# Stick-breaking attention weights from two sigmoids and a running product, transposed by TensorE

### What does this kernel compute?

```python
def _sb_block(q, k, v, bias, q_pos, k_pos):
    z = jnp.einsum('bqhd,bkhd->bhqk', q, k).astype(jnp.float32) * (HEAD_DIM ** -0.5)
    z = z + bias.astype(jnp.float32)[None, :, None, None]
    causal = k_pos[None, :] < q_pos[:, None]
    log_1m = jnp.where(causal, jax.nn.log_sigmoid(-z), 0.0)
    suffix = lax.cumsum(log_1m, axis=3, reverse=True) - log_1m
    att = jnp.where(causal, jnp.exp(jax.nn.log_sigmoid(z) + suffix), 0.0)
    return jnp.einsum('bhqk,bkhd->bqhd', att.astype(v.dtype), v)
```

### Which lines change?

The scores of the prompt are made with queries on the partitions and keys along the free axis. A pair is cut into three units (query tile 1; tile 3; tiles 0 and 2), 24 units in all. ScalarE takes sigmoid(-z) (`keep`) and sigmoid(z) (`take`) from PSUM; VectorE runs a product over `keep` from the last key to the first, in place, with `resets` starting it anew at a head or tile, and multiplies it with `take`; TensorE transposes the weights by 128x128 tiles, ScalarE copies them out of PSUM into the buffer of `keep`, and TensorE multiplies them with the values, now by 128 queries at a time. The cached keys of a sampled sequence are treated likewise, without the first transposition; its 8 new keys become a small step of their own for each sequence, whose product is handed on as the start value.

```diff
-            def suffix_part(j, i, low):
-
-                b0, part = 3 * j * 512, (sp_lo if low else sp_hi)[j]
-                pe.wait_ge(sp_lo_done if low else sp_hi_done, 2 * i + (j + 1))
-                for c in range(4):
-                    at, n = chunk_cols(c)
-                    pe.matmul(flat[:, b0 + at:b0 + at + n], lhsT=tri_r[:], rhs=part[:, at:at + n],
-                              start=False, stop=True, skip_group_check=True)
...
+            def turn(n):
+
+                pe.wait_ge(att_done, n + 1)
+                if n > 0:
+                    pe.wait_ge(w_done, n)
+                if n > len(TILES) and n % len(TILES) == 1:
+                    pe.wait_ge(new_w, n // len(TILES))
+                w = WIDTH[n % len(TILES)]
+                for j in range(2):
+                    for at in range(0, w, P):
+                        mm = pe.matmul(ps[:, T_BANK + j, at:at + P], lhsT=take[n % B_RING][:, j * w + at:j * w + at + P],
+                                       rhs=ident_f[:], is_transpose=True, start=True, stop=True, skip_group_check=True)
+                mm.then_inc(turned, 1)
...
+            def values(n):
...
+                for t, at in TILES[u]:
+                    for c in range(t + 1):
+                        for j in range(2):
+                            key = j * WIDTH[u] + at + c * P
+                            mm = pe.matmul(ps[HD * j:HD * j + HD, 6, t * P:(t + 1) * P],
+                                           lhsT=v_n[:, c, i * P + HD * j:i * P + HD * j + HD],
+                                           rhs=keep[n % A_RING][:, key:key + P], start=(c == 0), stop=(c == t),
+                                           skip_group_check=True)
...
-            def seq_suffix(i):
-                pe.wait_ge(seq_sp, i + 1)
-                pe.matmul(ps[:, 7, :], lhsT=tri_r[:].bitcast(F32), rhs=att_s[:], start=False, stop=True, skip_group_check=True)
-                pe.wait_ge(seq_later, PAGES * (i + 1))
-                mm = pe.matmul(ps[:, 7, :], lhsT=neg_ones_r[:].bitcast(F32), rhs=z_seq[:], start=False, stop=True,
-                               skip_group_check=True)
-                mm.then_inc(seq_suffixed, 1)
...
+            for s in range(NS - 1):
+                n = len(TILES) * (s + 1)
+                seq_scores(s)
+                values(n - 1)
+                scores(n + 2)
+                turn(n)
+                turn_new(s)
+                if n + 3 < UNITS:
+                    scores(n + 3)
+                new_scores(s + 1)
+                turn_seq(s)
+                values(n)
+                if n + 4 < UNITS:
+                    scores(n + 4)
+                seq_output(s)
+                turn(n + 1)
+                turn_output(s)
+                values(n + 1)
+                turn(n + 2)
...
+            def copy_weights(n):
+
+                w = WIDTH[n % len(TILES)]
+                act.wait_ge(turned, n + 1)
...
+                act.activation(two(keep[n % A_RING][:, 0:2 * w]), ps[:, T_BANK:T_BANK + 2, 0:w], ACT.Copy).then_inc(w_done, 1)
...
+            def multiply_on(n):
+
+                u = n % len(TILES)
+                w = WIDTH[u]
+                dve.wait_ge(kept, n + 1)
+                whole = keep[n % A_RING]
+                for lo, hi, first in ((0, 2 * w, RESET - w + 1),) if u < 2 else ((0, w, RESET - P + 1), (w, 2 * w, RESET - P + 1)):
+                    back = whole[:, lo:hi][:, ::-1]
+                    ins = dve.tensor_tensor_scan(back, back, resets[:, first:first + hi - lo][:, ::-1], 1.0, ALU.mult, ALU.max)
+                ins.then_inc(scanned, 1)
+
+            def weigh(n):
+
+                w = 2 * WIDTH[n % len(TILES)] - 1
+                dve.wait_ge(scanned, n + 1)
+                dve.wait_ge(taken, n + 1)
+                part = take[n % B_RING][:, 0:w]
+                dve.tensor_tensor(part, part, keep[n % A_RING][:, 1:1 + w], ALU.mult).then_inc(att_done, 1)
```

More of the change, by code:

```diff
@@ L62 @@
 HN = 3
-CONSTS = 21
-FIRST_CONSTS = 13
+CONSTS = 15
+FIRST_CONSTS = 9
 X_LOADS = 4
@@ L102 @@
 RING_AT = {n: r for r, n in enumerate(RING_PIECES)}
+TILES = (((1, 0),), ((3, 0),), ((0, 0), (2, P)))
+WIDTH = [sum((t + 1) * P for t, _ in tiles) for tiles in TILES]
+UNITS = PAIRS * len(TILES)
+A_RING, B_RING = 3, 2
+RESET = TP - 1
+UNITS_IN_Q = 4
 Block = namedtuple("Block", "phase layer unit half part k row pos")
@@ L216, in _banks @@
             if bl.part == 0:
-                banks = (6, 7) if bl.phase == "q" and bl.half else (1, 2, 3) if (bl.phase, bl.half) == ("k", 1)\
+                banks = (2, 3) if bl.phase == "q" and bl.half else (1, 2, 3) if (bl.phase, bl.half) == ("k", 1)\
                     else (0, 1, 2, 3)
@@ L460, in trunk_kernel @@
         at = [att_from, temp()[1]]
[L461 to L469, removed]
+        keep = [place(f"keep{j}", [P, 2 * TP], at=at) for j in range(A_RING)]
+        take = [place(f"take{j}", [P, 2 * TP], at=at) for j in range(B_RING)]
+        keep_s = place("keep_s", [P, TP + NS * TS], at=at)
+        take_s = place("take_s", [P, TP], at=at)
+        take_new = place("take_new", [P, NS * TS], at=at)
+        w_new = place("w_new", [P, P], at=at)
+        resets = place("resets", [P, 2 * TP], BF16, at=at)
+        neg_row = place("neg_row", [P, 1], at=at)
+        mask_seq = place("mask_seq", [P, P], BF16, at=at)
         key_at = at[0]
@@ L574, in trunk_kernel @@
         v_summed, v_new = sem("v_new_halves_summed"), sem("v_new_copied")
-        buffers_free, new_step = sem("attention_buffers_free"), sem("new_step")
+        buffers_free = sem("attention_buffers_free")
         k_in, v_in = ([sem(f"{n}_page_in{s}") for s in range(PAGES)] for n in "kv")
[L577 to L587, removed]
+        k_used, q_staged = sem("k_pages_used"), sem("q_seq_staged")
+        z_done, kept, taken, scanned, att_done, turned, w_done, av_done = (
+            sem(n) for n in ("z_done", "keep_done", "take_done", "keep_multiplied", "att_done", "att_turned", "w_copied",
+                             "av_done"))
+        new_z, new_kept, new_taken, new_scanned, new_att, new_turned, new_w = (
+            sem(f"new_{n}") for n in ("z_done", "keep_done", "take_done", "keep_multiplied", "att_done", "att_turned",
+                                      "w_copied"))
+        seq_kept, seq_taken, seq_scanned, seq_att, seq_turned, seq_w = (
+            sem(f"seq_{n}") for n in ("keep_done", "take_done", "keep_multiplied", "att_done", "att_turned", "w_copied"))
+        seq_av, seq_o_copied, seq_o_turned = (sem(f"seq_{n}") for n in ("av", "o_copied", "o_turned"))
         seq_bank_free, pair_bank_free, seq_hi_done, pair_hi_done = (
@@ L1055, in _, with scores @@
                     sum_new_values(1)
[L1057 to L1064, removed]
-                for c in range(4):
-                    at, n = chunk_cols(c)
+            def scores(n):
+                i, u = divmod(n, len(TILES))
+                before = n - 1 if n < UNITS_IN_Q else n - 2
+                if n == UNITS_IN_Q:
+                    for b in (Q1 + C - 2, Q1 + C - 1):
+                        wait_drained(pe, b)
+                else:
+                    if before >= 0:
+                        pe.wait_ge(taken, before + 1)
+                    if before >= len(TILES) and before % len(TILES) == 0:
+                        pe.wait_ge(new_taken, before // len(TILES))
+                    wait_drained(pe, Q1 + i)
+                for t, at in TILES[u]:
@@ L1072, in z_pair @@
                 for j in range(2):
[L1073 to L1076, removed]
+                    for t, at in TILES[u]:
+                        mm = pe.matmul(ps[:, z_bank(n) + j, at + t * P:at + (t + 1) * P], lhsT=mask[:], rhs=ident[:],
                                        start=False, stop=True, skip_group_check=True)
-                    mm.then_inc(z_done, 1)
@@ L1098, in av_pair @@
-            def av_pair(i):
-                if i > 0:
-                    pe.wait_ge(pair_bank_free, i)
[L1101 to L1107, removed]
+                mm.then_inc(z_done, 1)
@@ new lines, in new_scores @@
+            def new_scores(s):
+                n = len(TILES) * (s + 1)
+                if n >= UNITS:
+                    pe.wait_ge(taken, n - 1)
+                if s == 0:
+                    pe.wait_ge(taken, n + 1)
+                    for b in (Q1 + C - 2, Q1 + C - 1):
+                        wait_drained(pe, b)
+                pe.wait_ge(q_staged, 5 * s + 5)
+                cols = slice(NEW_Z, NEW_Z + NS * TS)
+                for a in range(2):
+                    for j in range(4):
+                        p = 2 * j + a
+                        pe.matmul(ps[32 * j:32 * j + 32, z_bank(n), cols], lhsT=q_seq[:, p, :], rhs=k_t[:, p, TP:TT],
+                                  start=(n >= UNITS and a == 0), stop=True, skip_group_check=True)
+                pe.matmul(ps[:, z_bank(n), cols],
```

(271 more changed lines are left out.)

234 lines of the change are left out of this document (31 added, 203 removed).

### What did one profiled run look like?

How to read it: one execution, slowest core, us unless ns; L and a number is a source line. 1 busy time by engine, 2 the same in 40 slices (tenths; PEclk the granted TensorE clock), 3 DMA queues, 4 the chain that set the end, 5 groups by cost and what they waited for, 6 DMA issues and landing times.

```text
span 1499.4 us, 28439 instructions
## 1 busy us (share of the span) xinstructions
PE 1462.2 (98%) x11276; PEld 1349.4 (90%) x11276; DVE 979.0 (65%) x1467; ACT 908.5 (61%) x1658; POOL 269.8 (18%) x469
## 2 busy tenths in 40 slices
PE   5999999999999999999999989999999999999998
PEld 4778669999999999999889856679999999999997
DVE  4889966878744878645545446664887744767643
ACT  4699977876634776535435556664767643666633
POOL 2489910000000332100000012210000000322200
PEclk9999999999999999999999999999999999999999
DMA  9877683355554545543336366653255554454653
GB/s 378 308 290 282 253 289 118 101 168 169 185 167 141 168 158 168 196 163 129 123 123 243 121 216 226 226 198 118 76 179 169 176 178 153 145 169 166 199 164 100
DMA packets 72116, 273.49 MB, mean 182 GB/s; under 512 B 8064, under 2 KB 10128, under 8 KB 71600
## 3 DMA queue, kind: packets, MB, share of 16 engines
q1 hardware_dynamic: 65824, 247.69, 48.2%
q0 software_dynamic: 5872, 23.64, 4.5%
q10 hardware_dynamic: 288, 0.35, 0.1%
HBM read 262.80 MB, written 8.85 MB: 181 GB/s over the span
## 4 chain that ended last, share of the span: by engine, by line
PE 86%; DVE 8%; ACT 3%; issue 2%; POOL 1%; DMA 0%; DVEq 0%; SPq 0%; ACTq 0%; POOLq 0%
PE ps L749 69%; DVE ps L1906 4%; PE ps L1014 3%; PE ps L724 2%; PE ps L1086 1%; PE ps L1069 1%; PE ps L1092 1%; PE ps L1153 1%; PE ps L1105 1%; PE ps L1120 1%; PE ps L819 1%; DVE y L1926 1%; PE ps L929 1%; ACT w_hi L1297 1%; PE ps L1023 0%
## 5 line engine op out<-in xcount | busy, mean ns | idle before, releaser
L1737 DVE TENSOR_TENSOR w_lo<-raw,w_hi 128x1024 fp32r<-128x1024 f32 (+1 forms) x296 | 387.2, 1309 | 228.4 <-ACT w_hi L1297 227.9
L749 PE MATMUL ps<-h_hi,w_hi 128*128 128x288 f32 x1920 | 525.0, 298 | 1.7 <-DVE h_lo L1811 1.7
L749 PE MATMUL ps<-h_lo,w_hi 128*128 128x288 f32 x1920 | 519.1, 294 | 0.0
L1297 ACT ACTIVATE w_hi<-raw 128x1024 fp32r<-128x1024 f32 (+1 forms) x309 | 346.9, 1124 | 106.0 <-PE ps L749 73.5
L749 PEld LDWEIGHTS ps<-h_hi,w_hi 128*128 128x128 f32 x1920 | 360.0, 187 | 7.9 <-DVE h_lo L1811 4.5
L749 PEld LDWEIGHTS ps<-h_lo,w_hi 128*128 128x128 f32 x1920 | 360.3, 188 | 1.1 <-issue 0.2
L749 PE MATMUL ps<-h_hi,w_lo 128*128 128x288 f32 x1920 | 312.5, 294 | 0.0
L749 PEld LDWEIGHTS ps<-h_hi,w_lo 128*128 128x128 f32 x1920 | 274.2, 188 | 0.0
L749 PE MATMUL ps<-act_hi,w_hi 128*128 128x288 f32 x704 | 193.2, 296 | 0.0
L749 PE MATMUL ps<-act_lo,w_hi 128*128 128x288 f32 x704 | 193.0, 297 | 0.0
L749 PEld LDWEIGHTS ps<-act_hi,w_hi 128*128 128x128 f32 x704 | 132.6, 188 | 0.0
(11 more groups left out here) (265 smaller groups left out, 2081.0 us busy)
## 6 DMA issues: line engine op xcount, KB each, us to landing
raw<-w_k_dram SPq DMA_DIRECT2D x245, 512.0 KB, 3.5
raw<-w_down_dram SPq DMA_DIRECT2D x64, 704.0 KB, 4.1
ada_w<-w_ada_dram SPq DMA_DIRECT2D x71, 512.0 KB, 6.2
k_page<-cache_kt_dram SPq DMA_DIRECT2D x32, 512.0 KB, 5.3
v_page<-cache_v_dram POOLq DMA_DIRECT2D x32, 512.0 KB, 5.3
ada_h<-w_ada_dram SPq DMA_DIRECT2D x7, 512.0 KB, 6.2
ada_u<-w_ada_dram SPq DMA_DIRECT2D x6, 512.0 KB, 15.1
ada_g<-w_ada_dram SPq DMA_DIRECT2D x6, 512.0 KB, 6.4
```

The source lines that it names most:

```text
L749: return pe.matmul(ps[:, BANK[b], 0:HALF], lhsT=w[s][:, kb * P:(kb + 1) * P], rhs=v[:, at, :] if down else v[:, at, lo:hi], start=(at == 0 ...
L1297: act.activation(w_hi[SLOT[n]][:, 0:cols], raw[s][:, 0:cols], ACT.Copy).then_inc(s_hi, 1)
L1737: dve.tensor_tensor(w_lo[s][:, 0:cols], raw[n % RING][:, 0:cols], w_hi[s][:, 0:cols].bitcast(F32), ALU.subtract).then_inc(s_lo, 1)
```

### How fast was the old version?

| | |
|---|---|
| median of 3 runs | 1502.61 us (1500.41 to 1502.86) |
| the profiled execution, its own time | 1501.28 us |
| its span in the profile | 1499.4 us |
| granted TensorE clock, mean | 0.999 |
| TensorE matmul busy | 1462.2 us (98%) |
| VectorE busy | 979.0 us (65%) |
| ScalarE busy | 908.5 us (61%) |
| GpSimd busy | 269.8 us (18%) |
| chain that ended last, by engine | PE 86%, DVE 8%, ACT 3%, issue 2%, POOL 1% |

### Faster or slower?

Change in run time: -2.3%.

The changed kernel takes 1466.85 us in the median (1466.53 to 1467.84); the kernel before took 1501.51 us in the same series. The ratio is 0.9772, 95% interval 0.9759 to 0.9784: 34.7 us faster. The prediction was 1478 us, range 1462 to 1495.

What follows compares the result with a forecast made beforehand. The prediction took TensorE's own queue to bound the attention step of 19.3 us. About 16.5 us per step saves 20 us over seven steps, and about 4 us more comes elsewhere: 1502.6 - 24 = 1478 us, range 1462 to 1495.

Steps and rivals of the forecast that it cites:

- TensorE's queue sets the pace: In the attention, TensorE's own queue was said to bound the old step of 19.3 us.
- Only 1.3 us of it is a wait: Of the old 19.3 us attention step, TensorE was said to wait only 1.3 us, for the weights' exp.
- 9.2 us: TensorE work removed per step: low and high suffix products, 3.5 us each, the sequence's triangle product, 1.1 us, and its twin.
- Twenty transposes cost 5.6 us, and 2.8 us if one pass is enough: TensorE work added per step: 20 prompt transposes of 128x128, 5.6 us at 0.28 us each, 2.8 us with one pass.
- The four transposes of the sequence stay: The sequence's four old transpositions on TensorE were to remain; they had cost 9.0 us for 64 records.
- TensorE needs 14 to 16.5 us, VectorE 11 to 14 us: Estimated work per changed attention step: TensorE 14 to 16.5 us, VectorE 11 to 14 us, close under TensorE.
- the upper bound: VectorE's running product per step was put at 3.0 us at the multiply's pace, 6 us at half of it.
- 1 to 2 us of new waits: about 16.5 us per step: Units crossing engines six times, with one bank pair for transposes, add 1 to 2 us: about 16.5 us per step.
- about 4 us more: Gain beyond the seven steps: the first pair's suffix products, also leaving the query phase, and small products made once, about 4 us.
- The way to a slower kernel: Unhidden serial chain from sigmoid to values: TensorE waits 5 us or more for VectorE, step 20.5 us, 1512 us; slower 0.08.

### Why was the prediction right, and what it missed?

The main cause: TensorE was busy 18.7 of a step's 19.3 us, and the change took suffix products of 7.6 us out of a step and put 20 one-pass transposes of 2.4 us in, while ScalarE's and VectorE's part was rearranged so that it doesn't stand in the way. A step now takes 15.83 us, TensorE busy 14.83 us of it. Over the seven steps from the first to the last sequence that is 23.3 us, with 5.5 us ahead of them and 4.4 us behind: 33.2 us of span, 34.7 us in the medians.

Point by point:

- "TensorE's queue sets the pace" was true of the kernel before, but the next limit lay close: VectorE freed the sequence's bank only 0.69 us before TensorE came to it. With nearly all of the low suffix products left out of it, 2.2 us of work a step, it gained 9.4 us, not 20; with nearly all suffix products of the prompt out it was 3.5 us slower. VectorE's 2.9 us of low parts stood in its queue ahead of the subtraction that frees the sequence's bank, and TensorE waited for it. With that work of VectorE cut as well, the first of these gained 19.6 us on the kernel before and the second 19.1 us. So the gain had two needs: less work for TensorE, and a VectorE queue that lets it go on. Even with the prompt's suffix products cut to one 128-column piece of each part, and VectorE's low parts as well, the old order needed 16.3 us a step at the full clock; the change needs 15.83 us with the product over the later keys included.
- "Only 1.3 us of it is a wait" and "9.2 us" of suffix products leaving a step were both read too large. TensorE stood idle 0.47 us; 1.3 us is the length of the exp that it waited for. The suffix products cost 7.6 us from start to start, as the lengths that were added up overlap.
- "Twenty transposes cost 5.6 us, and 2.8 us if one pass is enough": one pass is enough. Eight take 1.0 us, one record for each tile where the old transpositions have two. Written as ordinary products they made the changed kernel 17.5 us slower, half of its gain, which also shows that TensorE's queue still paces it.
- "The four transposes of the sequence stay": they got cheaper too, 0.66 us for the group where ordinary products take 1.16 us.
- "TensorE needs 14 to 16.5 us, VectorE 11 to 14 us": 14.83 and 13.22 us. For TensorE that is in part luck. The prediction's own terms give 18.0 - 9.2 + 2.8 + 1.5 = 13.1 us with one pass and 15.9 with two, not 14 and 16.5; with one pass, as it is, and 1 to 2 us of waits they lead to a step of 14.1 to 15.1 us, shorter than the measured one. Leaving open whether two passes are needed made up for the two misread terms. The running product goes at half pace, as the upper bound had it: 2.29 us for 1024 elements, where the multiply takes 1.21 us for 1023. That agrees with the Trainium skill, "DVE: opcode table, instruction layouts, handler registers and perf-mode slots", section 6, which gives the built-in `tensor_tensor_scan` half throughput.
- One step that was mis-sized is "1 to 2 us of new waits: about 16.5 us per step". The waits sum to 0.97 us (0.72 us for ScalarE's copy of the transposed weights, 0.25 us for GpSimd) and, with 14.83 us of work, the step to 15.83 us; that accounts for 3.3 us over seven steps (23.3 against 20).
- The other is "about 4 us more" for the rest. It was 9.9 us: 5.5 us ahead of the steps and 4.4 us behind them, where the suffix products of the last sequence (2.0 us) and of the last pair (1.4 us) left TensorE's queue; about 1 us of it isn't assigned. Ahead of the steps stood the small products made once, 3.5 us, and 1.6 us that the kernel before lost to the clock in a stretch that has no counterpart now (below); against them stands a new wait of 0.95 us for GpSimd's first staging. The remaining 1.3 us, in the query phase, wasn't followed.
- The way to a slower kernel, a serial chain of 5 us of waits, didn't come: TensorE waits 0.97 us in a step, and with VectorE's running product replaced by a plain operation of half its length the changed kernel gained 3.35 us, 0.2%. Which part of the rearrangement hides the chain, three small units for each pair, buffers in rings, or the new score banks, wasn't tried; that it is these is argued from the timelines only.

### What carries over to other kernels?

When one engine shows no waits, find out how far the next limit lies before pricing what leaves its queue: here 4.5 us of products taken out of each step bought nothing by themselves, since another engine's queue and then the clock took them back. A wait called "issue" is named by looking at what the other engines end just before it. And a transposition by the identity is worth writing in transpose mode: half the records, 17.5 us here.

### What did the runs show of the hardware?

**Taking work from TensorE can slow it.** In the kernel before with nearly all suffix products of the prompt out, TensorE had 1.70 us of work in a 4.70 us stretch, and right after it the granted clock fell to 0.50 (1.2 GHz), in each of the later steps anew; it cost 2.8 us a step. With VectorE's low parts cut as well, TensorE was busy 14.20 of 16.28 us, and the clock fell in every second of the later steps (the cached scores took 3.54 us for 1.95). With the low products alone out, 16.5 us of work in a step of 17.8 us, it stayed at 1.00 over the step. The kernel before itself had such a stretch, once. Its chain of waits:

```profile
857.83 1.16 PE ps L1174 x32
...
859.04 1.07 PE ps L1180 x4
860.11 0.33 PE ps L1185 x2
860.44 4.05 PE ps L1069 x16
```

and the windows over it:

```profile
858.00:860.40 2.40, 2.34 (x40) 1.17 (x37) 0.00 (x0) 0.00 (x0) 1.14 (x5) 1.00 0.72 277
860.40:864.50 4.10, 4.10 (x20) 2.28 (x19) 1.12 (x2) 1.23 (x2) 2.05 (x5) 0.58 0.69 229
```

L1069 takes 2.43 us in the later steps and 4.05 us here, behind products that use 64 rows or a single row of the array; a wait of 0.59 us for ScalarE stands ahead of these, and which of the two brought the clock down wasn't tried. So nearly full busy time in the 2.4 us ahead doesn't tell that the clock stays up. The changed kernel has neither those products nor a window under 1.00 in the attention, although 3.3 us of each step are transposes. The Trainium skill, "TensorE: Matmul & The Clock Gate", Part 4, says that transpose mode isn't counted as busy in the same way; nothing of it was to be seen at this share.

**VectorE holds GpSimd's copies up.** A copy of 64x32 elements took 0.2 us in the kernel before and up to 1.98 us in the changed one. GpSimd's timeline of the changed kernel:

```profile
881.62 3.58 POOL L2468 COPY q_seq<-q_t 64x32 f32<-64x32 f32 x4 [1.08 <-PE ps L1147]
```

and VectorE's over the same time:

```profile
881.31 2.29 DVE L2177 TENSOR_TENSOR_SCAN keep<-keep,resets 128x1024 f32<-128x1024 f32 x1 [1.29 <-ACT keep L1616]
883.52 1.26 DVE L2206 TENSOR_TENSOR_SCAN keep_s<-keep_s,resets 128x512 f32<-128x512 f32 x1
884.81 0.69 DVE L2239 CAST h_hi<-ps 128x512 fp32r<-128x512 f32 x1
```

Two of the four copies take 3.16 us while the running products go on, and two take 0.36 us in all once VectorE reads PSUM. With a plain operation in place of the running product the mean copy still took 0.39 us. That agrees with the Trainium skill, "GPSIMD Engine Reference", section 8: GpSimd shares its SBUF interfaces with VectorE, with contention where VectorE's instruction has two SBUF inputs. Here it costs TensorE 0.25 us a step; the chain of waits leads through these copies for over 3 us a step, which is their length and not what they cost.
